# Sliding mask queued three x tiles later, first query weights in column parts, key turns inside a projection tile, key copies in halves, norm pieces mixed

## The diff under test

- The load of `win`, with its wait for the search of row tile 1, is queued behind x tile 25 in place of x tile 22. The wait for the index scores stays where it was, ahead of the loads of the compression weights.
- For the first two of eight slices of the query weights, load, high part and low part go in three column parts (512, 512, 288), and the first row tile's matmuls wait for each operand as they come to it. Positions and frequencies are loaded behind the second slice.
- Query low parts: those of the indexer come first, those of the heads behind the first two key tiles.
- The turns of key tiles 0 and 1 stand behind slices 0 and 2 of x tile 4's projection. ScalarE's copy for x tile 5 moves behind the split of key tile 2.
- The copies into `k_1` for the window keys go in two halves of 1024 keys, the second half of both behind `pads(1, 0)`; the scores wait for them ahead of their last matmul, those of row tile 1 for both halves.
- The second Tanh moves behind the second exponential of the attention, and so does the gates' Exp.
- Ahead of the first norm of row tile 1, the moments of each half are mixed with the low parts of `h` and of the weights.
- The key weights and the later weights share one set of semaphores (`w_ld`), so the later waits are counted from 32 (`W_LOADED`); `wq_parts(k, c)` counts the parts done.

```diff
@@ -265,7 +266,8 @@
-    wq_ld, w_ld = ([sem(f"{name}{k}") for k in range(KT)] for name in ("q_w_ld", "p_w_ld"))
+    wq_ld, w_ld = [sem(f"q_w_ld{k}") for k in range(KT)], shared["w_ld"]
+    wq_part_ld = [[sem(f"q_w_part{k}{c}") for c in (1, 2)] for k in range(IN_PARTS)]
...
@@ -305,8 +311,12 @@
 
         for k in range(KT):
             sp.dma_start(xq_raw[:, k], ap["xq_t"][k * P:(k + 1) * P, :]).then_inc(wq_ld[k], 16)
-            sp.dma_start(wq_raw[:, k], ap["w_q"][k * P:(k + 1) * P, :]).then_inc(wq_ld[k], 16)
-            if k == 0:
+            if k < IN_PARTS:
+                for c, (lo, hi) in enumerate(QB):
+                    sp.dma_start(wq_raw[:, k, lo:hi], ap["w_q"][k * P:(k + 1) * P, lo:hi]).then_inc(wq_part_ld[k][c - 1] if c else wq_ld[k], 16)
+            else:
+                sp.dma_start(wq_raw[:, k], ap["w_q"][k * P:(k + 1) * P, :]).then_inc(wq_ld[k], 16)
+            if k == IN_PARTS - 1:
                 sp.dma_start(posi[:, :], ap["pos"]).then_inc(small_ld, 16)
                 sp.dma_start(freq[:, :], ap["freq"]).then_inc(small_ld, 16)
         load_w(0)
...
@@ -336,6 +346,7 @@
             load_x(n)
             if n == TILES + 6:
                 sp.wait_ge(relu_done, len(jobs))
+            if n == TILES + 9:
                 sp.wait_ge(search_set[1], 1)
                 sp.dma_start(win[:, :], ap["masks"].bitcast(BF16)[:, 0:WIN_COLS]).then_inc(win_ld, 16)
             if TILES + 6 <= n < TILES + 10:
...
@@ -404,10 +415,10 @@
             pool.wait_ge(pads_set, 2 * (2 * (1 - e) + b) + 1)
             pool.tensor_tensor(lo, src, hi.bitcast(F32), ALU.subtract).then_inc(pads_set, 1)
 
-        def augment_keys(i):
+        def augment_keys(i, lo=0, hi=SEQ, done=k_1_ld):
             own_rows, aug_rows = (slice(HEAD, P), slice(0, HEAD)) if i < 4 else (slice(0, HEAD), slice(HEAD, P))
-            pool.dma_start(k_1[i][own_rows, :], k_t[own_rows, i]).then_inc(k_1_ld[i], 16)
-            pool.dma_start(k_1[i][aug_rows, :], ap["consts"][aug_rows, CCOL["aug"]:CONST_COLS]).then_inc(k_1_ld[i], 16)
+            pool.dma_start(k_1[i][own_rows, lo:hi], k_t[own_rows, i, lo:hi]).then_inc(done[i], 16)
+            pool.dma_start(k_1[i][aug_rows, lo:hi], ap["consts"][aug_rows, CCOL["aug"] + lo:CCOL["aug"] + hi]).then_inc(done[i], 16)
 
         pool.wait_ge(trig_done, 6)
         for T in range(QT):
...
@@ -443,10 +454,12 @@
         pool.wait_ge(hid_full, 1)
         pads(0, 0)
         pool.wait_ge(hid_full, 2)
-        augment_keys(2)
-        augment_keys(3)
+        for i in (2, 3):
+            augment_keys(i, 0, SPAN)
         pool.wait_ge(hid_full, 3)
         pads(1, 0)
+        for i in (2, 3):
+            augment_keys(i, SPAN, SEQ, k_1_far)
         pool.wait_ge(hid_full, 4)
         for i in (0, 1, 4):
             augment_keys(i)
...
@@ -457,11 +470,16 @@
     @block.tensor
     def _(pe):
         def project_queries(k, T):
-            if T == 0:
-                pe.wait_ge(xq_lo_done, k + 1)
-                pe.wait_ge(wq_lo_done, k + 1)
             for c, (lo, hi) in enumerate(QB):
                 for i, (xs, ws, slot) in enumerate(((xq_hi, wq_hi, k % WQ_RING), (xq_hi, wq_lo, k), (xq_lo, wq_hi, k % WQ_RING))):
+                    if T == 0 and (c == 0 or k < IN_PARTS):
+                        if i == 0:
+                            pe.wait_ge(xq_hi_done, k + 1)
+                            pe.wait_ge(wq_hi_done, wq_parts(k, c))
+                        elif i == 1:
+                            pe.wait_ge(wq_lo_done, wq_parts(k, c))
+                        else:
+                            pe.wait_ge(xq_lo_done, k + 1)
                     mm = pe.matmul(banks[Q_BANKS[T][c]][:, 0:hi - lo], xs[:, k, T * P:(T + 1) * P], ws[:, slot, lo:hi],
                                    start=(k == 0 and i == 0), stop=(k == KT - 1 and i == 2))
             return mm
...
@@ -577,10 +595,8 @@
         project((3,))
         for n in range(FILLS, 2 * FILLS):
             fill(n)
-        turn_keys(0)
-        turn_keys(1)
         for n in range(4, TILES):
-            project((n,))
+            project((n,), {0: lambda: turn_keys(0), 2: lambda: turn_keys(1)} if n == 4 else {})
             turn_keys(n - 2)
         project((TILES, TILES + 1), {1: lambda: turn_keys(TILES - 2), 5: lambda: turn_keys(TILES - 1)})
         for n in range(TILES + 2, ALL - 1):
...
@@ -608,6 +624,12 @@
             act.activation(xq_hi[:, k], xq_raw[:, k], ACT.Copy).then_inc(xq_hi_done, 1)
 
         def high_wq(k):
+            if k < IN_PARTS:
+                for c, (lo, hi) in enumerate(QB):
+                    if c:
+                        act.wait_ge(wq_part_ld[k][c - 1], 16)
+                    act.activation(wq_hi[:, k, lo:hi], wq_raw[:, k, lo:hi], ACT.Copy).then_inc(wq_hi_done, 1)
+                return
             act.wait_ge(wq_ld[k], 32)
             if k >= WQ_RING:
                 act.wait_ge(multiplied, k - WQ_RING + 1)
...
@@ -708,8 +730,11 @@
         evacuate(0)
         for n in range(4, TILES):
             evacuate(n - 3)
+            if n == 4:
+                split_high(n - 2)
             high_x(n + 1)
-            split_high(n - 2)
+            if n > 4:
+                split_high(n - 2)
             mine = jobs_at.get(n, range(0))
             for r in mine[:2]:
                 rectify(r)
...
@@ -762,7 +787,6 @@
         for n in range(EARLY_QUADS):
             act.wait_ge(aug_turned, n + 1)
             act.activation(q_1[n][:, :, :], turned_ps[n][:, :].rearrange("p (h q) -> p h q", h=4), ACT.Copy).then_inc(aug_out, 1)
-        tanh(1)
 
     @block.vector
     def _(dve):
...
@@ -826,10 +855,12 @@
             for c, (lo, hi) in enumerate(QB):
                 dve.tensor_tensor(zq[:, T, lo:hi], banks[Q_BANKS[T][c]][:, 0:hi - lo], bias_q[:, lo:hi], ALU.add).then_inc(zq_done, 1)
 
-        def query_low(T):
+        def index_query_low(T):
             dve.wait_ge(q_hi_done, 2 * (T + 1))
             dve.tensor_tensor(iqs[:, T, :, 2:4], zq[:, T, IQ_AT:IW_AT].rearrange("p (h d) -> p h d", d=IDX_DIM).unsqueeze(2).broadcast_to([P, IDX_HEADS, 2, IDX_DIM]),
                               iqs[:, T, :, 0:2].bitcast(F32), ALU.subtract).then_inc(q_lo_done, 1)
+
+        def query_low(T):
 
             half = HEADS // 2
             q = zq[:, T, 0:IQ_AT].rearrange("p (h d) -> p h d", d=HEAD)
...
@@ -963,10 +994,12 @@
         for k in range(4, KT):
             low_w(k)
         dve.wait_ge(bias_k_ld, 32)
+        index_query_low(0)
+        take(0)
+        low_x(2)
+        take(1)
         query_low(0)
-        low_x(2)
-        take(0)
-        take(1)
+        index_query_low(1)
         query_low(1)
         low_x(3)
         for n in range(1, FILLS, 2):
...
@@ -978,11 +1011,11 @@
         split_low(0)
         take(2)
         split_low(1)
+        take(3)
         for n in range(FILLS + 1, 2 * FILLS, 2):
             take_fill(n)
         own.settle()
         dve.wait_ge(search_ld, 32)
-        take(3)
         for n in range(4, TILES):
             if n > 4:
                 take(n - 1)
...
@@ -1075,7 +1108,11 @@
         dve.wait_ge(hid_full, 6)
         dve.tensor_scalar(vc[0:N_CMP, :, 0:HEAD], small[1][0:N_CMP, :].rearrange("p (h n) -> p h n", h=2)[:, :, 0:HEAD], 0.5, None, ALU.mult).then_inc(cmp_done, 1)
 
-    return block_values, take_block_values
+    def tanh_values(act):
+        act.wait_ge(inner_done, 2)
+        act.activation(u[:, 2:4], u[:, 2:4], ACT.Tanh, scale=float(np.sqrt(2 / np.pi))).then_inc(tanh_done, 1)
+
+    return block_values, take_block_values, tanh_values
 
 
 PV_LAG = 2
...
@@ -1470,8 +1508,6 @@
                     pe.wait_ge(win_ld, 16)
                 if kind == "D":
                     pe.wait_ge(mask_d_done[T], 1)
-                if kind != "C":
-                    pe.wait_ge(k_1_ld[key_head(kind, g)], 32)
             if s >= ST_BANKS:
                 pe.wait_ge(exp_done, s - ST_BANKS + 1)
             w = q1 - q0
@@ -1494,6 +1530,10 @@
                 mask, b = natural(causal[:, :], rel, par), q0 + 2 * P // CORES
             if mask is not None:
                 pe.matmul(out[:, :, 0:b - a], mask, ident_b[:, a:b].unsqueeze(1).broadcast_to([P, 4, b - a]), start=False, stop=False, skip_group_check=True)
+            if s == plan.first[n] and kind != "C":
+                pe.wait_ge(k_1_ld[key_head(kind, g)], 32)
+                if kind == "W" and T:
+                    pe.wait_ge(k_1_far[key_head(kind, g)], 32)
             pe.matmul(out, keys_1, q_1[n % Q1_RING][:, :, q0:q1], start=False, stop=True).then_inc(st_done, 1)
 
         def pv(s):
...
@@ -1579,14 +1619,16 @@
                 act.wait_ge(moved[T], m - EARLY_STEPS[T])
             act.activation(junk_a[T][:, :], index[T][:, :], ACT.Sign, bias=at(T, "thr"), scale=-1.0, accum_out=at(T, "cnt")).then_inc(counted[T], 1)
 
-        act.activation(gate[:, :, :], gate[:, :, :], ACT.Exp, scale=-1.0).then_inc(gate_exp, 1)
-        act.wait_ge(hid_full, 4)
         for s in range(L):
```

(82 more changed lines are left out.)

## The computation

```
(dq, dk, dv, iq, iw, ik, nq, kcm, vcm, ksl, vsl, kwn, vwn, ng) = split_columns(x @ w_in + b_in)
dq, iq, dk, ik, nq, kcm, ksl, kwn = rope_partial(each, positions)
o_dsa = dsa_mixer(dq, dk, dv, iq, iw, ik)          # index scores, top 256 keys, softmax
o_nsa = nsa_mixer(nq, kc, vc, ksl, vsl, kwn, vwn, sigmoid(ng), ...)   # compressed, 8 selected blocks, window of 512
mixed = concat([group_rms(o_dsa), group_rms(o_nsa)]) * mix_gain
h = layer_norm(ALPHA * x + mixed @ w_out)
out = layer_norm(ALPHA * h + (silu(h @ w_gate) * (h @ w_up)) @ w_down)
```

## Baseline

| | before |
|---|---|
| time, median of 3 (lowest to highest) | 706.44 us (706.12 to 707.67) |
| profiled execution: time, span of the slowest core | 707.34 us, 705.5 us (core 1) |
| spans of cores 0 to 7 | 696.3, 705.5, 701.1, 696.9, 701.8, 697.6, 701.4, 699.9 us |
| mean granted clock of cores 0 to 7 | 0.993, 0.985, 0.991, 0.994, 0.987, 0.989, 0.989, 0.989 |
| TensorE busy | 667.8 us (95%) |
| VectorE, ScalarE busy | 446.9 us (63%), 360.4 us (51%) |
| query projection, 144 pieces of L465 in the chain | 10.11 us to 41.27 us |
| SyncE's queue at L339, waiting for `halves` | 8.9 us, once |
| TensorE at L491 waiting for `k_z` | 3.2 us, 2 times, longest 2.5 |
| TensorE at L538 waiting for `iq_t` | 0.9 us, once |
| TensorE at L1981 waiting for `f_h` | 1.4 us, once |

### Its profile

How to read it: one execution, slowest core, us unless ns; L and a number is a source line. 1 busy time by engine, 2 the same in 40 slices (tenths; PEclk the granted TensorE clock), 3 DMA queues, 4 the chain that set the end, 5 groups by cost and what they waited for, 6 DMA issues and landing times.

```text
span 705.5 us, 9288 instructions; the slowest of 8 cores (696.3 to 705.5 us)
## 1 busy us (share of the span) xinstructions
PE 667.8 (95%) x3202; PEld 513.3 (73%) x3202; DVE 446.9 (63%) x821; ACT 360.4 (51%) x582; POOL 144.4 (20%) x371
## 2 busy tenths in 40 slices
PE   4999999989959998999999999999999999999995
PEld 3888888878859996766544666557778888888884
DVE  4867488994748674877526998244856454545336
ACT  4735576774255454878776433373524434344330
POOL 0057456550014222222213300010000000000001
PEclk9999999999979999999999999999999999999998
DMA  8933121254262219300000047004537555555101
GB/s 252 302 103 118 60 90 59 91 164 110 77 205 99 76 30 210 66 1 2 0 1 2 0 150 301 1 1 179 227 137 276 181 189 179 182 179 178 60 1 60
DMA packets 23711, 81.21 MB, mean 115 GB/s; under 512 B 3312, under 2 KB 11248, under 8 KB 18288
## 3 DMA queue, kind: packets, MB, share of 16 engines
q1 hardware_dynamic: 22864, 75.37, 32.2%
q0 software_dynamic: 800, 5.24, 3.9%
HBM read 76.93 MB, written 1.05 MB: 111 GB/s over the span
## 4 chain that ended last, share of the span: by engine, by line
PE 84%; DVE 6%; DMA 5%; ACT 2%; issue 1%; POOL 1%; DVEq 0%; POOLq 0%; SPq 0%; ACTq 0%
PE bank L491 18%; PE bank L1945 15%; PE bank L1509 11%; PE bank L2008 8%; PE bank L465 4%; PE bank L1450 4%; PE bank L1497 4%; PE bank L1485 3%; PE bank L1964 3%; PE bank L1496 2%; DMA p_x_raw<-in_x_tiles 2%; PE bank L538 2%; DMA a_k<-in_consts 1%; PE bank L475 1%; DVE p_x_lo L815 1%
## 5 line engine op out<-in xcount | busy, mean ns | idle before, releaser
L2087 DVE TENSOR_TENSOR f_w_lo<-f_w_raw,f_w_hi 128x2048 fp32r<-128x2048 f32 x33 | 75.5, 2292 | 74.0 <-ACT f_w_hi L2038 73.8
L491 PE MATMUL bank<-p_w_hi,p_x_hi 128*128 128x480 f32 (+1 forms) x256 | 98.7, 386 | 11.5 <-DVE p_x_lo L815 7.9
L2038 ACT ACTIVATE f_w_hi<-f_w_raw 128x2048 fp32r<-128x2048 f32 x33 | 63.0, 1915 | 87.5 <-PE bank L1945 59.1
L1509 PE MATMUL bank<-a_p,v_all 128*65 128x512 f32 (+3 forms) x272 | 102.1, 458 | 0.0
L1567 ACT ACTIVATE a_p<-bank 128x512 f32<-128x512 f32 (+3 forms) x140 | 63.9, 468 | 68.6 <-PE bank L1497 68.2
L491 PE MATMUL bank<-p_w_hi,p_x_lo 128*128 128x480 f32 (+1 forms) x256 | 96.5, 377 | 0.0
L491 PE MATMUL bank<-p_w_lo,p_x_hi 128*128 128x480 f32 (+1 forms) x256 | 96.5, 377 | 0.0
L1485 PE MATMUL bank<-q_hh,k_t 128*128 128x512 f32 (+3 forms) x136 | 67.1, 494 | 3.7 <-DMA a_k<-in_consts 2.6
L1945 PE MATMUL bank<-f_w_lo,f_h_hi 128*128 128x512 f32 x160 | 62.5, 391 | 0.0
L491 PEld LDWEIGHTS bank<-p_w_hi,p_x_hi 128*128 128x128 f32 x256 | 48.8, 191 | 18.3 <-DVE p_x_lo L815 9.3
L1945 PE MATMUL bank<-f_w_hi,f_h_hi 128*128 128x512 f32 x152 | 60.8, 400 | 0.0
(11 more groups left out here) (306 smaller groups left out, 1442.9 us busy)
## 6 DMA issues: line engine op xcount, KB each, us to landing
f_w_raw<-in_w_all SPq DMA_DIRECT2D x37, 1024.0 KB, 5.0
p_x_raw<-in_x_tiles SPq DMA_DIRECT2D x32, 512.0 KB, 3.7
q_w_raw<-in_w_q SPq DMA_DIRECT2D x8, 656.0 KB, 11.3
a_k<-k_t POOLq DMA_DIRECT2D x5, 512.0 KB, 10.3
a_k<-in_consts POOLq DMA_DIRECT2D x5, 512.0 KB, 12.1
p_w_raw<-in_w_k SPq DMA_DIRECT2D x8, 240.0 KB, 16.4
p_w_raw<-in_w_v SPq DMA_DIRECT2D x8, 224.0 KB, 5.2
q_x_raw<-in_xq_t SPq DMA_DIRECT2D x8, 128.0 KB, 9.1
```

The costliest lines, as they stand in the source:

```text
L491: mm = pe.matmul(z_ps[n % 2][:, 0:cols], x_slot(xs, n)[:, k], ws[:, k, 0:cols], start=(k == 0 and i == 0), stop=(k == KT - 1 and i == 2))
L1509: pe.matmul(ps_o[n % 2][0:rows, :].rearrange("p (h q) -> p h q", h=4)[:, :, q0:q1], v, p_t[:, s % P_RING, 0:4 * (q1 - q0)].rearrange("p (h ...
L2038: act.activation(piece_hi(i), piece_raw(i), ACT.Copy).then_inc(w_hi_done, 1)
L2087: dve.tensor_tensor(piece_lo(i), piece_raw(i), piece_hi(i).bitcast(F32), ALU.subtract).then_inc(w_lo_done, 1)
```

## Forecast, written ahead of the run

TensorE, busy 95% of the span, was taken to bound the kernel. Gains of 11.3 + 3.0 + 2.0 + 1.5 = 17.8 us, less 2 given back, gave 706.4 - 15.8 = 690.6 us, range 686.0 to 698.0.

## On the chip

New time over old: 0.9764, so faster.

The changed kernel took 690.15 us (median; 689.82 to 690.44) against 706.44 us (706.12 to 707.67): a ratio of 0.9764, 95% interval 0.9745 to 0.9783.

The account below looks back on a forecast made before the run.

Parts of the forecast that it names:

- main step: Row tile 1's search: without TensorE's wait for an x tile and the low clock, about 11 us go (11.3 in the sum).
- a queue that stands: DMA queue behind the mask's wait for the search: stood 8.9 us, then TensorE waited 7.9 us for an x tile's low part.
- The step that missed: Core 1's granted clock of 0.79 over 24 us with 16.06 us busy: an estimated 3.4 us of lost work.
- the slowest core gains most: Without the x-tile wait and low clock, core 1 goes from 705.5 to about 694.2 us, core 0 from 696.3 to 691.6.
- The start: First query matmul: column parts bring it from 10.1 to near 7 us; 3.0 us gained, and the gain should stay.
- The key copies: Copies of the window keys: of a 2.6 us wait, halves and the later wait should save 2.0 us.
- The norm pieces and key turns: Norm pieces and key-tile turns hide waits of 1.4 and 0.9 us; together put at 1.5 us.
- The 2 us given back: Taken off the summed gain: cores reach the key copies nearer together, and the mask lands later, just ahead of early maxima.
- The feared cause: The mask, queued three tiles later, lands later, just ahead of the early maxima; part of a 2 us allowance.
- the way to 708 us: Late mask holds VectorE at the first early maximum; 7.9 us wait and clock loss return, key turns cost more; slower 0.03.

## Afterwards

### Why the prediction was right, and where a step of it missed

The prediction was 690.6 us for a measured 690.15, and its main step was the right one. The sizes of its terms were off in both directions and partly cancelled, so that the total came within 0.5 us is in part luck.

**Main cause.** The load of the sliding mask waited in SyncE's queue until the threshold search was set. Behind it stood the loads of the next x tiles, with the compression weights between them. TensorE ran dry for 3.3 to 7.9 us, depending on the core. With the mask queued three x tiles later, where its wait has long been over, this stretch is 9.7 us shorter on the slowest core. With the mask alone put back, the changed kernel took 700.15 us in place of 690.15; with the mask alone moved, the kernel before fell from 708.4 to 699.1 us. So it is more than half of the 17.5 us by which the slowest core's span fell.

**The mechanism behind it** was told as a queue that stands. It is two thirds a pile (6.4 of the 9.4 us that the mask's place cost on that chip): with the mask left standing and only the four compression loads moved away, the kernel took 702.1 us against 708.4. The x tile was issued just as late, but without those loads around it, and the wait fell from as much as 7.9 to at most 3.2 us. The prediction did not separate the two.

**Size of that term: 11.3 us predicted, 9.7 measured.** The prediction added TensorE's wait of 7.9 us and 3.4 us for a low clock. The step that missed was the clock: its price was busy time times one minus the mean granted clock (0.79) of a stretch of 24 us. But the clock was low for 10 us, and in more than half of them TensorE stood idle, where a low clock costs nothing. Matmuls ran at half speed for 4.5 us, which is 2.2 us; with the 7.9 us of waiting that is 10.1 us, near the 9.7 measured.

**That the slowest core gains most** was right: the slowest core's span fell by 17.5 us (705.5 to 688.0), the fastest one's by 10.4 (696.3 to 685.9).

**The start: 3.0 us predicted, 3.1 measured at the end of the query projection.** The right sum hid two misses, and was luck. The first matmul came at 5.7 us, not near 7; but 1.3 us were given back inside the projection, where the whole gain was to stay. ScalarE began to copy the third slice at 13.8 us in both kernels, and that slice took TensorE 0.9 us longer, 0.6 of it waiting for the low part; the first slice took 0.5 us longer. With the slices whole again, the kernel took 2.2 us more by the times and 0.8 by the ratios to the kernel before, and the last query matmul started at 40.4 us (median of the cores), against 40.7 in the kernel before and 37.6 after. That splitting a load lets some of it start sooner is also what the Trainium skill says, page "Perfetto Trace Analysis", section "DMA Optimizations". The trace agrees: by core the first matmul started at 5.2 to 6.8 us with the column parts, and at 7.6 to 9.5 us with whole slices. It shows the bound as well: the third slice, still whole, was copied no earlier.

**The key copies: 2.0 us predicted, 3.9 measured** by putting whole copies back (694.3 against 690.4 us). The wait is 2.6 us in the profile before; left out was that the clock falls behind a wait of that length on some cores. With whole copies, core 1 waited 2.8 us and then ran at 0.50, and ended at 692.1 us; core 2 waited 1.6 us, kept its clock and ended at 687.9. Not all of that lies here, as core 1's clock was also low from 150 to 154 us and core 2's was not.

**The norm pieces and key turns: 1.5 us predicted.** By the two traces alone, the stretch with the first norm is 1.4 us shorter and the one with the key turns 0.6; neither was tried by itself. In the second, TensorE's wait for `k_z` fell from 3.2 to 2.0 us and that for `iq_t` from 0.9 to 0.2, but a new one of 1.3 us for `k_split` came up. Part of the turns' gain may be that of the earlier index low parts, which the traces can't part from it.

**The 2 us given back** came near the right number for the wrong reason. The terms sum to 17.8 us. The spans of the two profiled executions differ by 17.5, but the median times by only 16.3, as the profiled execution of the kernel before (707.34 us) was 0.9 us above its median. The feared cause was there (VectorE stood 3.58 us for the mask that now lands late), but the next tile's low part stands ahead of that wait in its program, and TensorE lost 0.3 us. This is also why the way to 708 us, in which that wait holds up the next tile's low part, did not come about. What did give time back was not foreseen: the shorter key copies uncovered a wait of 0.7 us for the compressed keys, on all eight cores.

### What to carry to other kernels

In a queue that is served in program order, a transfer that must wait for a computation belongs behind those that feed the bottleneck, and what it releases all at once counts as much as how long it stood: look at when the loads behind it are issued, and at how long each then takes to land. With several cores the slowest one sets the time, so read waits for transfers on every core: with the mask alone moved, the wait for the key copies was 1.0 us on one core and 2.9 us on another. When a wait goes, look for the one that it hid. To price a low clock, count only the matmuls that ran in it, not the mean clock of a stretch with idle time in it.

### What the runs showed of the hardware

The granted clock fell about 2.3 us into TensorE's idle time on core 1 of the kernel before (work ended at 193.7 us, the clock was 0.51 from 196), and rose 4.5 us after matmuls began again. Yet waits of similar length did not all bring it down. With the mask alone moved, core 5 waited 2.8 us for the key copies and its clock stayed at 1.00; core 3 of the same execution waited 2.9 us and its clock fell (from 262 to 264 us it was 1.00 on core 5 and 0.50 on core 3). With whole copies in the changed kernel, two cores waited 1.6 us each, and the clock fell to 0.50 on one and stayed at 1.00 on the other. So a wait of 1.6 to 3 us may or may not bring the clock down; where it fell behind the x tile, it cost another 2.2 us.

At the start of the program the rows of the clock and of the matmuls do not agree. Core 1 of the kernel before:

```profile
12.39 0.63 PE L465 MATMUL bank<-q_w_hi,q_x_lo 128*128 128x512 f32 x1
15.41 0.39 PE L465 MATMUL bank<-q_w_hi,q_x_lo 128*128 128x512 f32 x1
10.00:14.00 4.00, 3.89 (x11) 1.00 0.96 313
```

The granted clock reads 1.00, yet matmuls of the same shape took 0.63 us for the first 5 us of work and 0.39 us from then on. In the changed kernel it is the same from 5.7 to 11 us, so the earlier start did not get rid of this slow stretch, but moved it forward.

Neighbouring cores moved data at uneven rates, and the one whose loads were released later waited longer. From 188 to 202 us of the kernel before (each core's time counts from its own first instruction), the rates of cores 0 to 7 were 283, 227, 234, 281, 234, 285, 242 and 282 GB/s. Part of the difference is that the slower core of each pair put out its mask load 1.2 to 1.8 us later, as core 1 at 188.11 us against core 0:

```profile
186.65 0.33 SPq L340 DMA_DIRECT2D a_win<-in_masks  x1
```

But from 190 to 200 us, with loads in flight on all of them, it is still 291 to 303 GB/s against 252 to 267. The slower core had the longer wait for its x tile (7.9, 6.4, 7.2 and 7.2 us against 3.4, 4.0, 3.3 and 3.7). In the changed kernel with the mask put back, and in the kernel before with the compression loads moved away, the core that put out its mask load later also waited longer in seven pairs of eight. The sum of a pair was 510 to 524 GB/s. That the two cores of a pair share one memory's bandwidth is what the Trainium skill says, page "HBM Reference", section "Specifications (TRN2)"; the pairs in these rows agree with it, though no run here had one core of a pair alone.
